# Gated recurrence output laid out with tokens on partitions: squares summed along the free dimension, normed output turned by transposes

**Profiler page.** The page is one execution under the profiler, slowest core; times in us unless marked ns, Lnnn a source line. Parts: engine busy times, 40 slices in busy tenths (PEclk is TensorE's granted clock), DMA queues, the critical chain, the costliest instruction groups (busy, mean ns, idle before and its releaser), DMA issues.

```text
span 1038.9 us, 15069 instructions; the slowest of 8 cores (1034.0 to 1038.9 us)
## 1 busy us (share of the span) xinstructions
PE 1005.8 (97%) x5414; PEld 490.1 (47%) x5414; DVE 463.7 (45%) x651; ACT 414.9 (40%) x706; POOL 23.2 (2%) x49
## 2 busy tenths in 40 slices
PE   4799999999999999999999899999999999999997
PEld 4555545454545454444444444444444444444444
DVE  5777665576667576436564331212121121232223
ACT  3895743768677675233343321111111111111112
POOL 2000000000000000000000000000000000000000
PEclk9999999999999999999999999999999999999999
DMA  9993334033000262542337544020302216222211
GB/s 196 227 225 103 84 62 82 1 60 64 1 1 2 38 99 67 88 115 87 118 122 156 153 97 81 1 41 1 65 17 37 45 17 202 102 106 102 81 61 62
DMA packets 20233, 84.88 MB, mean 82 GB/s; under 512 B 2368, under 2 KB 2368, under 8 KB 16960
## 3 DMA queue, kind: packets, MB, share of 16 engines
q0 software_dynamic: 5904, 33.03, 19.3%
q1 hardware_dynamic: 14112, 50.62, 14.5%
q10 hardware_dynamic: 144, 0.26, 0.1%
HBM read 100.16 MB, written 16.78 MB: 113 GB/s over the span
## 4 chain that ended last, share of the span: by engine, by line
PE 93%; DMA 3%; ACT 2%; issue 1%; DVE 1%; SPq 0%; ACTq 0%; POOL 0%; DVEq 0%; POOLq 0%
PE pf L737 62%; PE pf L1284 15%; PE pf L746 9%; PE pf L764 2%; DMA ring<-x_prev 1%; PE pf L1149 1%; ACT arena L715 1%; DMA ring<-wall 1%; PE pf L970 1%; PE pf L795 1%; DVE arena L864 0%; PE pf L1121 0%; PE pf L830 0%; PE pf L1082 0%; PE pf L1101 0%
## 5 line engine op out<-in xcount | busy, mean ns | idle before, releaser
L737 PE MATMUL pf<-hT,ring 128*128 128x512 bf16 x2688 | 599.2, 379 | 2.3 <-ACT arena L715 1.9
L737 PEld LDWEIGHTS pf<-hT,ring 128*128 128x128 bf16 x2688 | 261.6, 98 | 314.4 <-issue 5.2
L1284 PE MATMUL pf<-ring,arena 128*128 128x512 bf16 (+1 forms) x726 | 152.2, 373 | 0.0
L715 ACT ACTIVATE arena<-pf 128x512 f32<-128x512 f32 (+3 forms) x164 | 99.0, 643 | 97.5 <-PE pf L737 86.1
L715 ACT ACTIVATE rtmp<-pf 128x512 f32<-128x512 f32 (+1 forms) x89 | 52.9, 595 | 186.8 <-PE pf L737 186.8
L1284 PEld LDWEIGHTS pf<-ring,arena 128*128 128x128 bf16 x726 | 71.0, 98 | 81.2
L719 DVE TENSOR_TENSOR arena<-rtmp,pf 128x512 bf16<-128x512 f32 (+1 forms) x69 | 46.9, 679 | 133.0 <-PE pf L737 128.2
L746 PE MATMUL pf<-ring,arena 128*128 128x512 bf16 x384 | 91.1, 384 | 3.7 <-DMA ring<-wall 3.4
L737 PE MATMUL pf<-arena,ring 128*128 128x512 bf16 x320 | 79.8, 379 | 0.9 <-ACT arena L715 0.9
L715 ACT ACTIVATE rtmp<-hT 128x1024 bf16<-128x1024 f32 (+2 forms) x18 | 17.3, 963 | 123.3 <-DVE hT L719 123.3
L719 DVE TENSOR_TENSOR arena<-arena 128x512 bf16<-128x512 f32 (+2 forms) x62 | 55.6, 897 | 23.1 <-ACT arena L715 20.8
(11 more groups left out here) (96 smaller groups left out, 664.2 us busy)
## 6 DMA issues: line engine op xcount, KB each, us to landing
ring<-wall POOLq DMA_DIRECT2D x25, 1024.0 KB, 11.1
ring<-x_prev SPq DMA_DIRECT2D x16, 512.0 KB, 8.8
ring<-x_main SPq DMA_DIRECT2D x16, 512.0 KB, 4.7
arena<-x_main SPq DMA_DIRECT2D x16, 512.0 KB, 4.5
x1spill<-arena SPq DMA_DIRECT2D x16, 512.0 KB, 2.9
hT<-x1spill SPq DMA_DIRECT2D x16, 512.0 KB, 3.2
out<-hT SPq DMA_DIRECT2D x15, 512.0 KB, 2.6
ring<-wall POOLq DMA_DIRECT2D x6, 512.0 KB, 6.4
```

What stands on the lines that cost most here:

```text
L715: P.op("act", lambda E: E.activation(out=rs(out), in_=rs(in_), func=func, **kw), reads=reads, writes=writes, dur=dur, aset=ASET[func] if f ...
L737: last = E.matmul(pb(bk)[:, 0:ncol], lhsT=sl[:, o_:o_ + 128], rhs=rhs[:, c, :], start=(c == 0), stop=(c == kc - 1))
L1284: last = E.matmul(pb(bk)[:, 0:w], lhsT=act_v(c)[:, n * 128:(n + 1) * 128], rhs=rl[c], start=(c == 0), stop=(c == 21))
```

**Timings so far.**

| what | value |
|---|---|
| time, median of 3 runs | 1044.02 us (1042.1 to 1044.39) |
| time of the profiled execution | 1040.56 us |
| its span, slowest core (all cores) | 1038.9 us (1034.0 to 1038.9) |
| PE (TensorE) busy | 1005.8 us, 97% of the span |
| DVE (VectorE) busy | 463.7 us, 45% |
| ACT (ScalarE) busy | 414.9 us, 40% |
| chain that ended last | PE 93%, DMA 3%, ACT 2%, issue 1%, DVE 1% |
| granted TensorE clock, all cores | 0.997 to 0.999 of full speed |

**Computes.**

```python
# B=4, L=4096, D=1024; 4 heads, head_dim 128, HG_WIDTH 512
h = rmsnorm(x, norm_mix_g)
q_raw, f_raw, i_raw, g_raw, c_gate, b_gate, xb, gate_a, gate_b = split(h @ w_in)
o = hgrn2_chunkwise(q, 1 - f, heads(i_raw), log(f))      # gated linear recurrence
o = rmsnorm(o, norm_g) * silu(heads(g_raw))              # per head, over its 128 columns
y_a = o @ w_branch_a
y_b = short_conv(c_gate, b_gate, xb) @ w_branch_b
x = x + (sigmoid(gate_a) * y_a + sigmoid(gate_b) * y_b) @ w_out
x = x + swiglu(rmsnorm(x, norm_ffn_g))
return rmsnorm(x, norm_final_g)
```

**Modification.** The operands of the two output matmuls change places, so the recurrence's output has tokens on partitions and the 4x128 features along the free dimension. The gate g is projected in the same layout (by the helper for token-major results, with its weights packed for it). The squares are summed by a VectorE reduction per chunk into `sso`, [128, 4 chunks, 4 heads]; one Ln and one Exp of its 16 columns give all factors of a block. VectorE multiplies each chunk by its factors into bf16, TensorE turns the 16 squares of 128x128 of a block by transposes (64 in all), and ScalarE copies the turned tiles, two chunks at a time, into `og` with the norm's gain as scale. The ones matrix and its matmuls are gone.

```diff
@@ -375,7 +375,7 @@
 def slab_table():
     sp = {}
     for n, nm in enumerate(["q", "f", "i", "g", "c", "bg", "xb", "ga0", "ga1", "gb0", "gb1"]):
-        sp[nm] = [("rhs" if nm == "i" else "fm", "w_in", 0, 8, n * 512, 512, 0)]
+        sp[nm] = [("rhs" if nm in ("i", "g") else "fm", "w_in", 0, 8, n * 512, 512, 0)]
     for n in range(2):
         sp[f"wab{n}"] = [("fm", "w_a", 0, 4, n * 512, 512, 0), ("fm", "w_b", 0, 4, n * 512, 512, 2048)]
         sp[f"wo{n}"] = [("rhs", "w_out", 0, 8, n * 512, 512, 0)]
@@ -413,7 +413,7 @@
 
         cst = sb("cst_sb", [128, NCST], F32)
         ident = sb("ident", [128, 128], BF16)
-        ones_f = sb("ones_f", [128, 128], F32)
+        sso = sb("sso", [128, NCH, 4], F32)
         cmask = sb("cmask", [128, 128], U8)
         smask = sb("smask", [128, 2 * T], BF16)
         diagw = sb("diagw", [128, 12, 128], BF16)
...
@@ -521,7 +521,7 @@
         khat = khat_v.rearrange("p (h t) -> p h t", t=T)
         ktok = ktok_v.rearrange("p (t d) -> p t d", d=512)
         vv = v_v.rearrange("p (t d) -> p t d", d=512)
-        gsil = gsil_v.rearrange("p (h t) -> p h t", t=T)
+        gsil = gsil_v.rearrange("p (t d) -> p t d", d=512)
 
         hpre, b_hpre = [], []
         for i in range(2):
@@ -696,7 +696,6 @@
 
         def late_consts():
             P.op("dve", lambda E: E.tensor_copy(out=cmask[:], in_=mskf), reads=[b_mskf], writes=[b_cmask])
-            P.op("dve", lambda E: E.memset(ones_f[:], 1.0), writes=[b_ones])
             P.op("dve", lambda E: E.memset(smask[:], 1.0), writes=[b_smask])
             P.op("dve", lambda E: E.memset(smask[:].rearrange("p (c j) -> p c j", j=CH)[:, :, 0:1], 0.0),
                  reads=[b_smask], writes=[b_smask])
@@ -1030,7 +1029,7 @@
                     [b_T[i], EE[h // 2][1][h % 2]], [b_qin])
                 yield 8 * MMC
                 bg = F_()
-                mm_fm(bg, sg, b_sg, h, 8, 0, hT, b_h)
+                mm_tok(bg, lambda c: hT[:, c, h * 128:(h + 1) * 128], [sg[:, c * 512:(c + 1) * 512] for c in range(8)], b_sg + [b_h[h]])
                 actf(gsil[:, h, :], bank(bg), AF.Silu, [bg.buf], [b_gsil])
                 yield 8 * MMC
             c1(0)
@@ -1069,6 +1068,8 @@
                 av, ab_ = area(f"sqx{bb}{q}", v + 2048 * q, 2048, F32)
                 sqx.append((av, ab_))
 
+        b_sso = bufs("sso", NCH)
+
         def core_gen(b):
             sqs = sq_tiles(b)
 
@@ -1118,15 +1119,17 @@
                     last = None
                     for h in range(4):
                         hc = slice(h * 128, (h + 1) * 128)
-                        last = E.matmul(pb(BO)[:, hc], lhsT=vv[:, c, hc], rhs=AT[c % 2][:, h, :], start=(h == 0), stop=False,
+                        last = E.matmul(pb(BO)[:, hc], lhsT=AT[c % 2][:, h, :], rhs=vv[:, c, hc], start=(h == 0), stop=False,
                                         skip_group_check=True)
-                        last = E.matmul(pb(BO)[:, hc], lhsT=Sb[c % 2][:, h, :], rhs=qin[:, h, cs], start=False, stop=True,
+                        last = E.matmul(pb(BO)[:, hc], lhsT=qin[:, h, cs], rhs=Sb[c % 2][:, h, :], start=False, stop=True,
                                         skip_group_check=True)
                     return last
                 P.op("pe", fn, reads=[b_v[c], b_AT[c % 2], b_Sb[c % 2], b_qin], writes=[BO.buf], dur=0.75)
                 actf(sqs[c][0], bank(BO), AF.Square, [BO.buf], [sqs[c][1], BO.buf])
-                stt(t1g[c][0].rearrange("p (h j) -> p h j", j=128), bank(BO).rearrange("p (h j) -> p h j", j=128), cst[:, HGN:HGN + 1],
-                    gsil[:, :, cs], [BO.buf, b_cst, b_gsil], [t1g[c][1]])
+                tt(t1g[c][0], bank(BO), gsil[:, c, :], ALU.mult, [BO.buf, b_gsil], [t1g[c][1]])
+                P.op("dve", lambda E: E.tensor_reduce(out=sso[:, c, :], in_=sqs[c][0].rearrange("p (h j) -> p h j", j=128),
+                                                      axis=mybir.AxisListType.X, op=ALU.add),
+                     reads=[sqs[c][1]], writes=[b_sso[c]], dur=0.7)
 
             sc(0)
             pm(0)
@@ -1144,14 +1147,31 @@
 
         def onorm_gen(b):
             sqs = sq_tiles(b)
+            actf(sso[:], sso[:], AF.Ln, b_sso + [b_cst], b_sso, scale=1.0 / 128, bias=cst[:, EPS:EPS + 1])
+            actf(sso[:], sso[:], AF.Exp, b_sso, b_sso, scale=-0.5)
+            otk = []
             for c in range(NCH):
-                bk = F_()
-                P.op("pe", lambda E, bk=bk, c=c: E.matmul(pb(bk), lhsT=ones_f[:], rhs=sqs[c][0], start=True, stop=True),
-                     reads=[b_ones, sqs[c][1]], writes=[bk.buf], dur=0.92)
-                actf(sqs[c][0], bank(bk), AF.Ln, [bk.buf, b_cst], [sqs[c][1]], scale=1.0 / 128, bias=cst[:, EPS:EPS + 1])
-                actf(sqs[c][0], sqs[c][0], AF.Exp, [sqs[c][1]], [sqs[c][1]], scale=-0.5)
-                tt(og_[b][0][:, :, c * CH:(c + 1) * CH], t1g[c][0].rearrange("p (h j) -> p h j", j=128),
-                   sqs[c][0].rearrange("p (h j) -> p h j", j=128), ALU.mult, [t1g[c][1], sqs[c][1]], [og_[b][1]])
+                ov = sqs[c][0].bitcast(BF16)[:, 0:512]
+                tt(ov.rearrange("p (h j) -> p h j", j=128), t1g[c][0].rearrange("p (h j) -> p h j", j=128),
+                   sso[:, c, :].rearrange("p (h o) -> p h o", o=1).to_broadcast([128, 4, 128]), ALU.mult,
+                   [t1g[c][1], b_sso[c]], [sqs[c][1]])
+                otk.append(ov)
+                if c % 2 == 1:
+                    tb = F_()
+                    tbv = bank(tb).bitcast(BF16)
+
+                    def tr(E, c=c, tbv=tbv):
+                        last = None
+                        for q in range(2):
+                            for h in range(4):
+                                n = q * 4 + h
+                                last = E.transpose(out=tbv.res()[:, n * 128:(n + 1) * 128],
+                                                   in_=otk[c - 1 + q][:, h * 128:(h + 1) * 128], identity=ident[:])
+                        return last
+                    P.op("pe", tr, reads=[sqs[c - 1][1], sqs[c][1], b_ident], writes=[tb.buf], dur=0.5)
+                    actf(og_[b][0][:, :, (c - 1) * CH:(c + 1) * CH].rearrange("p h (c t) -> p h c t", t=CH),
+                         tbv.rearrange("p (c h t) -> p h c t", h=4, t=CH), AF.Copy, [tb.buf, b_cst], [og_[b][1]],
+                         scale=cst[:, HGN:HGN + 1])
                 yield 0.9
 
         def gates_gen(b, half, singles, dst, b_dst):
```

More of the change, by code:

```diff
@@ L473, in bufs @@
             return [Buf(f"{pre}{i}") for i in range(n)]
-        b_cst, b_ident, b_ones, b_cmask, b_smask, b_diagw, b_U, b_W, b_sv, b_e1, b_G, b_e2l, b_zcol, b_hcol = (
-            Buf(n) for n in ["cst", "ident", "ones", "cmask", "smask", "diagw", "U", "W", "sv", "e1", "G", "e2l", "zcol", "hcol"])
+        b_cst, b_ident, b_cmask, b_smask, b_diagw, b_U, b_W, b_sv, b_e1, b_G, b_e2l, b_zcol, b_hcol = (
+            Buf(n) for n in ["cst", "ident", "cmask", "smask", "diagw", "U", "W", "sv", "e1", "G", "e2l", "zcol", "hcol"])
         b_Sb, b_AT, b_stat = bufs("Sb", 2), bufs("AT", 2), bufs("stat", 8)
```

**Forecast.** TensorE was taken to bound the kernel where the change acts: 13.7 us of ones matmuls less 3.6 us of transposes is 10.1 us less, with perhaps 1 us of latency exposed. The forecast was 1034.5 us, range 1030 to 1041.

**Outcome.** Run time went down by 0.82%.

The changed kernel takes 1034.62 us (median of 4, 1033.41 to 1035.37) against 1044.2 us before; the ratio is 0.9918, 95% interval 0.9904 to 0.9933.

A forecast was written before the change was run, and what follows sets the result against it.

The forecast's parts named there:

- TensorE bounds the stage, so what leaves it shortens the end: In a block's dense stage and recurrence, TensorE is busy for all of 52 us, VectorE for 36.06, ScalarE for 35.31.
- 10.1 us less on TensorE: Over four blocks, f32 matmuls with the ones matrix (13.7 us) go and transposes (3.6 us) come; other matmuls count nothing.
- ScalarE's and VectorE's work is paid for only where TensorE waits for it: Per block, ScalarE loses eight 0.69 us passes and gains two 1.1 us copies; VectorE gains 2.8 us of reductions, with room.
- A latency of 4 to 5 us before the transposes, mostly hidden, perhaps 1 us exposed: After the last output matmul: square, reduction, table load, tiny activations, two products; other matmuls fill it, 1 us over four blocks.
- The strongest way to the other side: TensorE waits 3 to 4 us per block for banks, ScalarE's tiny activations or VectorE's state update: 1047 us; slower had 0.07.
- 1034.5 us: Predicted time of the whole changed kernel, range 1030 to 1041 us; faster had a chance of 0.84, same 0.09.

**Why the prediction was right.**

The measured cause, outright: TensorE sets the time of the stage that holds the change (from the 32 projection matmuls near 70 us to the first transposes behind the recurrence), and the change takes work from it. Four blocks spent 4 x 3.43 = 13.7 us on f32 ones matmuls; they now spend 4 x 0.89 = 3.6 us on transposes. The stage fell from 398.6 to 389.0 us and the kernel by a ratio of 0.9918 (0.9904 to 0.9933).

- *TensorE bounds the stage, so what leaves it shortens the end.* Right. With the four f32 matmuls of a block put back beside the transposes, and nothing else altered, the kernel took 1045.46 us (ratio 1.0023) against 1033.89 us without them, and the stage grew by 13.2 us.
- *10.1 us less on TensorE*, f32 ones matmuls less transposes. Right to half a microsecond: the stage is 9.6 us shorter. The ones matmuls (four per block, which the prediction counted as eight by their records) were worth all of their 3.43 us: the kernel that has them and the transposes has a stage longer by 3.6 us, the transposes alone, than the kernel before. What is missing are pauses that the new order brings ahead of output matmuls, 0.12 us in each of three blocks and 0.17 us in the first, 0.54 us in all. They stand where VectorE has only just written the operand, a wait that is inferred from the times and not named by the trace; with the ones matmuls put back they are gone, and so that stage grew by 13.2 us and not by 13.7.
- *ScalarE's and VectorE's work is paid for only where TensorE waits for it.* Right, with a limit. VectorE took 10.8 us of reductions, and the trace lists no wait of TensorE for one; the pauses don't come from them either, as VectorE was idle for 1.84 us ahead of the late write in the second block. With ScalarE's eight Ln and Exp passes per block put back the ratio was 0.9917, as without them (0.9909), though the stage grew by 2.2 us, because 33 us of added ScalarE time (12 more table loads in it) made TensorE wait in one block, 0.5 us for VectorE behind ScalarE and 1.25 us for a bank.
- *A latency of 4 to 5 us before the transposes, mostly hidden, perhaps 1 us exposed.* Hidden is right, the size was too small: the products were ready nearly 7 us after the last output matmuls, since all four products (2.5 us) and not two stood ahead of the transposes, and VectorE's product with the gate ahead of the last reduction. TensorE filled it with 36 matmuls of a branch and of the next block, and none of it shows as idle time before the transposes.
- *The strongest way to the other side*, waits of 3 to 4 us per block for banks or for ScalarE: none were found. The waits of TensorE that the trace lists in the stage sum to 3.2 us before and 3.1 us after.
- *1034.5 us.* Measured 1034.62. From 1044.0 us the terms give 1033.9 to 1034.9, without and with the 1 us allowed for the latency. That it came out to 0.1 us is luck: the latency cost nothing, the pauses that were not foreseen cost 0.54 us, and single executions lay between 1033.41 and 1035.37 us. The stage carries the gain; outside of it the profiled cores differ by more than the error of the sum. The stage began at 68.5 to 71.0 us on the cores before and at 68.9 to 74.7 us after, and what follows it took 566.2 to 569.5 us before and 565.7 to 571.2 us after.

What the prediction didn't see: the layout isn't needed for the gain. With the old layout kept and only the squares and the ones matrix turned to bf16, the kernel took 1033.64 us (ratio 0.9907, 0.9891 to 0.9923), the same as with the new layout, by 0.86 us of ones matmuls per block. The saving is that of the f32 operands: a 128x512 ones matmul in f32 took 0.86 us (two records of 0.43), one in bf16 0.216 us, a factor of 4. The Trainium skill, "FP8 and Floating Point Precision", section "TensorE Precision Notes", says that true FP32 takes four passes through the array; the factor of 4 in time agrees, though the trace shows two records, not four, for such a matmul. What remains for the token layout is that its sum of squares stays in f32.

**What to carry to other kernels.**

Where TensorE's chain has no gaps, a change is priced by what it adds to and takes from TensorE alone, and the other engines are looked at for waits, not for sums; small pauses ahead of late operands, 0.54 us here, can hide in the busy time. Ahead of a new layout, look at the type of the operands: a reduction by a ones matrix in f32 cost four times that in bf16 here, and a few words of the old kernel gave the same 1% (at the price of rounding the squares). Measure such a change between two fixed points of the trace that enclose it: here the cores of a kernel agreed within 0.2 us there, while their spans differed by up to 9 us.

**What the runs showed of the hardware.**

Three things were not expected. First, the start of the kernel, which the change doesn't touch, differs from core to core by up to 6 us in one execution of the changed kernel. The stretches of core 3 and then of core 1 (columns: stretch, its length, busy us and instructions of PE, PEld, DVE, ACT, POOL, granted clock, DMA share, GB/s):

```profile
20.00:30.00 10.00, 5.97 (x104) 5.82 (x104) 3.59 (x7) 4.00 (x4) 0.00 (x0) 1.00 1.04 235
30.00:40.00 10.00, 8.55 (x33) 3.54 (x34) 5.15 (x6) 7.49 (x16) 0.53 (x1) 0.66 0.86 265
40.00:50.00 10.00, 7.62 (x62) 4.72 (x60) 9.21 (x10) 6.29 (x15) 0.53 (x1) 0.88 1.02 166
```
```profile
20.00:30.00 10.00, 6.81 (x110) 6.63 (x108) 2.60 (x6) 3.80 (x4) 0.00 (x0) 1.00 1.03 256
30.00:40.00 10.00, 9.80 (x64) 5.19 (x64) 9.26 (x12) 9.08 (x20) 0.53 (x1) 1.00 0.83 231
40.00:50.00 10.00, 7.78 (x80) 6.59 (x79) 8.67 (x12) 8.98 (x21) 0.53 (x1) 1.00 1.00 202
```

After a stretch in which TensorE was busy for 5.97 of 10 us, core 3's granted clock averaged 0.66 of full speed, so part of that time was at the lower of its two levels (1.2 and 2.4 GHz); core 1 kept the upper one. Core 3 entered the stage of the change at 74.72 us, core 1 at 68.9 us. Why one core drops and another doesn't was not tried.

Second, the VectorE reduction of 512 f32 columns to 4 sums took 676 ns, no more than the product of f32 operands of the same width (686 ns). The Trainium skill, "VectorE: DVE Perf Modes", section "Rules for kernel authors", calls the reduction the slowest operation of that engine; against f32 operands this trace shows no difference.

Third, 128x128 transposes in a row cost 0.89 us for 16, 56 ns each, while one record shows 219 ns: the pipelined price is the one that stands on the chain. The Trainium skill, "TensorE: Matmul & The Clock Gate", section "Part 4: PE-mode transpose", gives some 275 ns for one in the context of a kernel; by that figure, taken as what each adds, the 64 transposes would have taken 17.6 us, an estimate; the chain shows 3.6 us.
